# A hybrid decoder layer in float32: buffers, step order and one more block by seven products in gate/up

## The chip, the core and the metric

The kernel runs on one core of a Trainium2 chip, as one program. The metric is the device time of one execution in microseconds (us); lower is better. The core has five engines that run side by side and wait for each other by semaphores: TensorE (PE, matrix products; its weight loads are shown as PEld), VectorE (DVE), ScalarE (ACT), GpSimd (POOL) and SyncE (SP, which here issues the loads). Sixteen DMA engines move data between the chip's main memory and the core's on-chip memory, which has 128 partitions.

## The reference

One decoder layer on 256 tokens of width 2048, all in float32: attention of two head groups with an output projection, and then a gated feed-forward part of inner width 8192 with a causal convolution over three tokens.

```python
def layer(x):
    h = rms_norm(x, attn_pre_g)
    mix = attention_of_both_head_groups(h @ w_qkv)         # 16 heads of 128
    x = x + rms_norm(mix @ w_o, attn_post_g)
    h = rms_norm(x, ffn_pre_g)
    g = h @ w_gate                                         # 256 x 8192
    u = h @ w_up
    gp = pad(g, two tokens of zeros in front)
    g = conv_b + sum(gp[j:j + 256] * conv_w[j] for j in range(3))
    y = (gelu_tanh(g) * u) @ w_down                        # 256 x 2048
    return x + rms_norm(y, ffn_post_g)
```

## The kernel before

**Exact products from short numbers.** A float32 operand is split into a high part, which ScalarE makes by a cast (`slot_high`, line 906), and a low part, which VectorE makes by subtracting the high part (`slot_low`, line 1572). Three matmuls, low by high, high by low and high by high, stand for one product of float32 matrices. The weights come from main memory by 512 KB loads into *stages*; high and low parts go into *slots* (`w_hi`, `w_lo`). A unit is 1,024 columns of a stage or slot.

**Stages of the program.** First the four quads of query, key and value projections with attention between them, then the output projection, then the first 512 columns of gate and up by a plain loop (`F_UNITS`, sixteen units), and from there on a list of *blocks*. Fifteen groups of eight blocks do the rest of gate and up, 512 columns of both in a group (`F_GROUPS`, `D0 = 120` blocks). Two passes of 32 blocks follow for the down projection. Every engine walks the same list: SP loads, ScalarE casts, VectorE subtracts, TensorE multiplies.

**Seven products for eight.** A block is a product of a 2 x 2 arrangement of 128 x 128 row tiles by 2 x 2 weight tiles of 512 columns. A plain block (`plain_block`, line 2092) takes eight tile products, 24 matmuls. A block whose place in the group is in `F_SUMMED` takes seven (`summed_block`, lines 2073 to 2075), 21 matmuls, by the scheme of Strassen and Winograd. For it VectorE forms sums of weight tiles (`weight_sum_13`, `weight_sum_2`, `weight_sum_4`, lines 1583, 1590, 1596) into `scratch` and `factors`, and four slots, not two, are cast and subtracted (the first with half the columns). The sums of the rows are made once, during the sixteen units ahead of the list (`normed_sums`, `normed_sum_low`, at `SUMS_AT`), and kept in `h_sums`. The four joint products of a group collect in banks of their own; behind the group's block 7 ScalarE takes the first out (`take_first_product`) and VectorE adds the four up (`joint_products`); in the next group's block 0 VectorE adds TensorE's other sums (`add_rows`, line 1650), for which it waits for the last block of the group before.

**Gating, one group behind.** While a group of products runs, the group before it is finished in `gating_steps`, called after each unit `n` (0 to 15) of a plain block: ScalarE scales rows; VectorE turns the gate rows in blocks of 32 x 32 (`turn_gate`) and later the up rows (`turn_up`, line 1451); GpSimd moves the turned quadrants by 16 small copies each (line 1076); ScalarE applies the last convolution tap (`conv_tap_2`, line 856), VectorE the other two (line 1470); ScalarE applies gelu (`ffn_gelu`, line 863); VectorE multiplies by the up rows into `aT` (`gated_rows`, line 1491). The order is set by these lines:

```python
        GATE_ADD_AT, UP_ADD_AT, ACT_SCALE_AT, GATE_TURN_AT, UP_TURN_AT = 1, 2, 3, 3, 7
        CONV_AT, GATED_AT, ACT_GELU_AT = (10, 11, 13), 15, 14
```

A number n belongs to unit n % 2 of block n // 2; a step at n stands behind that unit's cast or subtraction.

**Buffers.** Gate and up have four stages and four slots: a load waits (`wait_for_unit`, on `s_lo`) until the unit four before it has its low part, and a cast waits (on `s_used`) until TensorE has used the unit four before it. In the down passes two more of each come in. The 80 KB arena in which the last slots lie fills up from below with `aT`, 4 KB a partition for each gate/up group. The gain rows of the last normalization (`ffn_g`, 8 KB a partition) are loaded ahead of the list and read near the end.

Of the kernel before, what the change touches and what calls it, by code (L numbers as in the profile page):

```python
# [52 lines left out]
D0 = F_GROUPS * CHUNK_UNITS  # L53
F_SUMMED = (2, 4)
SUMMED = ((8, 10, 13, 15, 17, 20, 22, 25, 27, 29), (4, 6, 9, 11, 14, 16, 19, 21, 24, 27))
SLOTS = 6
STAGES = 6
A_SLOTS = 6
WIDE_STAGE_FROM = 3
KEYS = 3 * P  # L60
SCALE = float(DH) ** -0.5
# [44 lines left out]
def layer_kernel(nc, x, positions, attn_pre_g, w_qkv, moba_dil_g, w_o, attn_post_g, ffn_pre_g,  # L106
                 w_gate, w_up, conv, w_down, ffn_post_g, identity, score_mask, key_count,
                 rope_cols, out):
    with ExitStack() as ctx:
        def sb(name, shape, dt=F32):  # L110
            return ctx.enter_context(nc.sbuf_tensor(name, shape, dt))

        def sem(name):
            return ctx.enter_context(nc.semaphore(name))
# [22 lines left out]
        post_g = sb("post_g", [P, D])  # L137
        h_sums = nc.alloc_sbuf_tensor_at("h_sums", [P, len(F_SUMMED), 2, 2, SEQ], F32R, offset=post_at)
        ffn_g = sb("ffn_g", [P, D])
        cols = sb("cols", [P, 3 * KT])  # L140
        conv_c = sb("conv_c", [P, 4, FT])
# [67 lines left out]
        for s in range(RING, SLOTS):  # L209
            w_hi.append(place(f"w_hi{s}", [P, UNIT], F32R, at=(64 + 8 * (s - RING)) * KIB))  # L210
            w_lo.append(place(f"w_lo{s}", [P, UNIT], F32R))
        BLOCKS = SEQ // QUADRANT
        gate_F = gate_rows_f.rearrange("p t (f c) -> p (t f c)", f=CT).rearrange(
# [38 lines left out]
        Q_BANK, V_BANK, WARM_BANK, S_BANK, O_BANK = 0, 2, 5, 6, 7  # L252
        SUMS_AT = tuple(10 + 2 * x for x in range(len(F_SUMMED)))
        GATE_ADD_AT, UP_ADD_AT, ACT_SCALE_AT, GATE_TURN_AT, UP_TURN_AT = 1, 2, 3, 3, 7
        CONV_AT, GATED_AT, ACT_GELU_AT = (10, 11, 13), 15, 14
        PAIR = 2 * P
# [35 lines left out]
        s_ffn_g = sem("ffn_gain_rows_loaded")  # L292
        s_stage = [sem(f"stage_full{s}") for s in range(STAGES)]
        s_hi = sem("w_hi_ready")
# [124 lines left out]
        def resid_done(c, t):  # L419
# [3 lines left out]
                  + [(F_GROUPS + p, q) for p in range(PASSES) for q in range(PAIRS)])  # L423
        SUMS = (F_SUMMED,) * F_GROUPS + SUMMED
        FIRSTS = [blocks.index((G, 0)) for G in range(len(SUMS))]
# [9 lines left out]
        slot_of, slot_free, first_slot, last_slot, entry, entry_block = [], [], [], [], [], []  # L435
        in_turn = [(s, BASE - RING + s + 1) for s in range(RING)]
        for g in range(len(blocks)):
            if g == WIDE_FROM:
                in_turn = [(s, 0) for s in range(RING, SLOTS)] + in_turn
            first_slot.append(len(slot_of))  # L440
            for v in range(first_slot[g], first_slot[g] + (4 if is_summed(g) else 2)):
                s, free = in_turn.pop(0)
                slot_of.append(s)
                slot_free.append(free)
                in_turn.append((s, BASE + v + 1))
            last_slot.append(len(slot_of) - 1)
# [17 lines left out]
        stages_in_turn = [(s, s - RING) for s in range(RING)]  # L464
        loads = [BASE // RING] * RING + [0] * (STAGES - RING)
        for u in range(2 * len(blocks)):
            if u == 2 * (D0 + WIDE_STAGE_FROM):
                stages_in_turn = [(s, None) for s in range(RING, STAGES)] + stages_in_turn
# [11 lines left out]
        def pair_stage(g):  # L480

            s = stage_of[2 * g]
            return (stage_all[:, s * UNIT:(s + 2) * UNIT] if s < RING
                    else stage_wide[:, (s - RING) * UNIT:(s - RING + 2) * UNIT])
# [37 lines left out]
        def _(sp):  # L522
# [70 lines left out]
            load_ffn(0)  # L593
            sp.dma_start(ffn_g[:, :], ffn_post_g.to_broadcast((P, D))).then_inc(s_ffn_g, 16)
            def wait_for_unit(u):

                if stage_before[u] is None:
                    sp.wait_ge(s_used, block_used(D0 - 1))
                else:
                    sp.wait_ge(s_lo, unit_taken(stage_before[u]))  # L600

            for g, (G, q) in enumerate(blocks):
                if g < D0:
                    wait_for_unit(2 * g)
# [22 lines left out]
        def _(act):  # L627
# [216 lines left out]
            def normed_sum_high(x):  # L844

                act.wait_ge(s_y_out, OUT_CHUNKS * TT)
                act.wait_ge(s_h_sum, 4 * (x + 1))
                nc.scalar.copy(h_sums[:, x, 0, :, :], h_sum).then_inc(s_h_sum_hi, 1)

# [97 lines left out]
            for g, (G, q) in enumerate(blocks):  # L947
# [9 lines left out]
                else:  # L957
                    for j in range(2):
                        unit_high(g, j)
                        if G <= F_GROUPS:  # L960
                            gating_steps(G, 2 * q + j)
                if g - 3 in ENDS:
                    take_first_product(ENDS.index(g - 3))
                if g == D0 + PAIRS + 3:
# [132 lines left out]
        def _(dve):  # L1097
# [417 lines left out]
            def normed_sum_low(x):  # L1515

                dve.wait_ge(s_h_sum_hi, x + 1)
                nc.vector.tensor_tensor(h_sums[:, x, 1, :, :], h_sum, h_sums[:, x, 0, :, :].bitcast(F32),
                                        ALU.subtract).then_inc(s_h_sum_lo, 1)
# [164 lines left out]
            for g, (G, q) in enumerate(blocks):  # L1684
# [61 lines left out]
        def _(pe):  # L1746
# [318 lines left out]
            def summed_rows_of(g, part):  # L2065

                q = blocks[g][1]
                return h_sums[:, F_SUMMED.index(q), part, :, :] if g < D0 else (a_hi, a_lo)[part](entry[g] + 1)

# [138 lines left out]
```

## Time and profile before

| | us |
|---|---|
| median of 3 runs | 1432.68 (1432.63 to 1433.73) |
| the profiled execution's own time | 1432.29 |
| its span, first to last instruction | 1430.5 |
| TensorE busy | 1413.1 (99%) |
| VectorE busy | 1239.6 (87%) |
| ScalarE busy | 822.3 (57%) |
| GpSimd busy | 359.3 (25%) |

In the profile a line of a view has an engine, a line of the kernel, the operation, the tile written and the tiles read, and a count. "Busy" is the time in which an instruction of the group runs. Matmuls are pipelined: each is shown as 0.39 us though one starts every 0.23, so the start times tell the rate. The same holds, less strongly, for VectorE: a low part lasts 1.22 us and the next starts after 1.14. In square brackets at a row's end stands how long the engine sat idle before it, and what ended that. Times count from the span's start.

### The profile page before, as it was taken

How to read it: one execution, taken by the hardware profiler on the slowest of the kernel's cores; microseconds unless marked ns; L12 is line 12 of the kernel's file. 1: busy time of each engine (PE TensorE's matmuls, PEld its weight loads, DVE VectorE, ACT ScalarE, POOL GpSimd, SP SyncE). 2: the span in 40 equal slices, each digit the busy share in tenths (PEclk: the TensorE clock that was granted, in tenths of full speed). 3: DMA queues.
4: the chain of work that ended last, by engine and by line, in shares of the span. 5: the costliest groups of instructions: out<-in, count | busy, mean ns of one | idle time of the engine just before them, and what ended most of it. 6: DMA issues, size and time to landing. Idle time of an engine off the chain costs nothing.

```text
span 1430.5 us, 18897 instructions
## 1 busy us (share of the span) xinstructions
PE 1413.1 (99%) x6502; PEld 1170.6 (82%) x6502; DVE 1239.6 (87%) x1867; ACT 822.3 (57%) x1082; POOL 359.3 (25%) x609
## 2 busy tenths in 40 slices
PE   9999999999999999999999999999999999999997
PEld 9888888888878788877888888888787888888886
DVE  6857678965586899999999999999998999999997
ACT  7455545554574655665655655655655666766663
POOL 0701020720003224443324443234443000000000
PEclk9999999999999999999999999999999999999999
DMA  8765666555666667767667767677768666666662
GB/s 267 219 186 154 193 189 187 166 163 178 176 186 207 211 214 227 235 208 225 211 215 230 235 210 226 213 222 220 235 209 266 196 200 214 197 207 208 204 214 96
DMA packets 149706, 293.75 MB, mean 205 GB/s; under 512 B 17232, under 2 KB 30832, under 8 KB 149360
## 3 DMA queue, kind: packets, MB, share of 16 engines
q1 hardware_dynamic: 132416, 274.71, 61.1%
q0 software_dynamic: 16384, 16.81, 4.3%
q8 instruction: 49, 0.80, 0.2%
q10 hardware_dynamic: 816, 1.09, 0.2%
q14 instruction: 41, 0.34, 0.1%
HBM read 273.67 MB, written 2.10 MB: 193 GB/s over the span
## 4 chain that ended last, share of the span: by engine, by line
PE 54%; DVE 26%; DMA 13%; issue 4%; ACT 2%; SPq 1%; DVEq 0%; POOL 0%; ACTq 0%; POOLq 0%
PE psum L2092 17%; DMA stage<-in_w_up 13%; DVE w_lo L1572 11%; PE psum L1865 7%; PE psum L1869 7%; PE psum L1867 7%; PE psum L1832 3%; DVE scratch L1583 2%; PE psum L2073 2%; PE psum L2074 2%; PE psum L2075 2%; DVE act_g L1470 2%; PE psum L1836 2%; DVE factors L1590 2%; DVE factors L1596 2%
## 5 line engine op out<-in xcount | busy, mean ns | idle before, releaser
L2092 PE MATMUL psum<-w_hi,hT 128*128 128x512 f32 x2112 | 575.3, 389 | 4.3 <-DVE w_lo L1572 4.1
L2092 PEld LDWEIGHTS psum<-w_hi,hT 128*128 128x128 f32 x2112 | 395.5, 188 | 90.2 <-issue 8.3
L906 ACT CAST w_hi<-stage 128x1024 fp32r<-128x1024 f32 (+1 forms) x326 | 312.9, 989 | 228.4 <-DMA stage<-in_w_up 132.8
L1572 DVE TENSOR_TENSOR w_lo<-stage,w_hi 128x1024 fp32r<-128x1024 f32 (+1 forms) x326 | 365.2, 1145 | 46.3 <-ACT w_hi L906 46.1
L2092 PE MATMUL psum<-w_lo,hT 128*128 128x512 f32 x1056 | 325.2, 389 | 0.0
L1104 DVE TENSOR_TENSOR w_lo<-stage,w_hi 128x1024 fp32r<-128x1024 f32 x141 | 175.6, 1250 | 89.6 <-ACT w_hi L638 88.6
L638 ACT CAST w_hi<-stage 128x1024 fp32r<-128x1024 f32 x141 | 147.8, 1050 | 179.4 <-PE psum L1869 143.0
L2092 PEld LDWEIGHTS psum<-w_lo,hT 128*128 128x128 f32 x1056 | 198.2, 188 | 41.3
L1076 POOL DMA_DIRECT2D gate_rows_f<-gate_T x256 | 135.2, 537 | 377.2 <-DVE gate_T L1451 323.2
L1076 POOL DMA_DIRECT2D up_rows_f<-up_T x256 | 135.0, 536 | 48.7 <-DVE up_T L1451 39.7
L1865 PE MATMUL psum<-w_hi,hT 128*128 128x512 f32 x312 | 124.9, 400 | 0.0
L1869 PE MATMUL psum<-w_hi,hT 128*128 128x512 f32 x312 | 121.8, 390 | 0.0
L1867 PE MATMUL psum<-w_lo,hT 128*128 128x512 f32 x312 | 121.7, 390 | 0.0
L2073 PE MATMUL psum<-w_hi,hT 128*128 128x512 f32 x246 | 97.6, 397 | 2.7 <-DVE w_lo L1572 2.4
L1064 POOL TENSOR_TENSOR rms_row<-var,minus_half 128x1 f32<-128x1 f32 x4 | 2.6, 645 | 372.6 <-DVE var L1154 367.1
L2074 PE MATMUL psum<-w_lo,hT 128*128 128x512 f32 x246 | 95.8, 390 | 0.0
L2075 PE MATMUL psum<-w_hi,hT 128*128 128x512 f32 x246 | 95.8, 389 | 0.0
L906 ACT CAST w_hi<-factors 128x1024 fp32r<-128x1024 f32 x50 | 52.6, 1052 | 45.4 <-PE psum L2092 45.1
L1470 DVE SCALAR_TENSOR_TENSOR act_g<-gate_rows_f,conv_c,act_g 128x248 f32<-128x248 f32 (+3 forms) x256 | 70.1, 347 | 0.0
L1869 PEld LDWEIGHTS psum<-w_hi,hT 128*128 128x128 f32 x312 | 58.6, 188 | 12.5
L1865 PEld LDWEIGHTS psum<-w_hi,hT 128*128 128x128 f32 x312 | 58.6, 188 | 12.1 <-DVE hT L1133 0.3
L1867 PEld LDWEIGHTS psum<-w_lo,hT 128*128 128x128 f32 x312 | 58.7, 188 | 11.7
(227 smaller groups left out, 2071.7 us busy)
## 6 DMA issues: line engine op xcount, KB each, us to landing
stage<-in_w_gate SPq DMA_DIRECT2D x128, 512.0 KB, 4.1
stage<-in_w_up SPq DMA_DIRECT2D x128, 512.0 KB, 5.1
stage<-in_w_qkv SPq DMA_DIRECT2D x93, 512.0 KB, 3.8
stage<-in_w_down SPq DMA_DIRECT2D x86, 512.0 KB, 4.7
stage_wide<-in_w_down SPq DMA_DIRECT2D x42, 512.0 KB, 4.7
stage<-in_w_o SPq DMA_DIRECT2D x32, 512.0 KB, 3.9
gate_rows_f<-gate_T POOLq DMA_DIRECT2D x256, 32.0 KB, 3.8
up_rows_f<-up_T POOLq DMA_DIRECT2D x256, 32.0 KB, 3.6
```

What stands on the lines that cost most here:

```text
L638: nc.scalar.copy(w_hi[s][:, :], stage[s][:, :]).then_inc(s_hi, 1)
L906: nc.scalar.copy(w_hi[slot_of[v]][:, 0:width], src).then_inc(s_hi, 1)
L1076: nc.gpsimd.dma_start(dst[b * QUADRANT:(b + 1) * QUADRANT, a::P // QUADRANT, :, :], src[a * QUADRANT:(a + 1) * QUADRANT, b, :, :, :]).then ...
L1104: nc.vector.tensor_tensor(w_lo[s][:, :], stage[s][:, :], w_hi[s][:, :].bitcast(F32), ALU.subtract).then_inc(s_lo, 1)
L1572: nc.vector.tensor_tensor(w_lo[slot_of[v]][:, 0:width], src, w_hi[slot_of[v]][:, 0:width].bitcast(F32), ALU.subtract).then_inc(s_lo, 1)
L1865: nc.tensor.matmul(o, lo[:, k, ts], w_hi[s][:, w], start=(k == 0), stop=False, skip_group_check=True)
L1867: nc.tensor.matmul(o, hi[:, k, ts], w_lo[s][:, w], start=False, stop=False, skip_group_check=True)
L1869: ins = nc.tensor.matmul(o, hi[:, k, ts], w_hi[s][:, w], start=False, stop=last and kk == 1, skip_group_check=True)
L2073: nc.tensor.matmul(o, lo, w_hi[w][:, cs], start=start, stop=False, skip_group_check=True)
L2074: nc.tensor.matmul(o, hi, w_lo[w][:, cs], start=False, stop=False, skip_group_check=True)
L2075: return nc.tensor.matmul(o, hi, w_hi[w][:, cs], start=False, stop=False, skip_group_check=True)
L2092: ins = nc.tensor.matmul(c_bank(G, t, c), a[:, j, ROWS[t]], w[slot_of[v]][:, COLS[c]], start=(q == 0 and j == 0 and n == 0), stop=False, s ...
```

## The change

- `F_SUMMED` goes from blocks 2 and 4 to blocks 2 and 5, and a third, block 3, in groups 0 to 10 (`EARLY_GROUPS = 11`). The sums of rows for the third lie in `h_sums_early`, in the arena, where `aT` of group 11 comes later.
- Gate and up get two more slots (48 to 64 KB of the arena, until `aT` reaches them: one retires at group 14, the other at group 12) and two more stages (where `ffn_g` lies, until the down passes have wide stages). `ffn_g` is loaded at block 16 of the first down pass.
- The gating steps move: both convolution steps behind unit 9 (ScalarE) and 9 and 12 (VectorE), the up turn behind unit 8, the product behind unit 14, where ScalarE's gelu is.
- The joint products are taken behind block 7 as before, which is now two blocks after the last such block.
- The product waits from group 11 on for TensorE's last block of the group before.

```diff
-F_SUMMED = (2, 4)
+F_SUMMED = (2, 5, 3)
+EARLY_GROUPS, LATE_SUMS = 11, 2
...
+EARLY_SLOTS, EARLY_STAGES = (SLOTS, SLOTS + 1), (STAGES, STAGES + 1)
+RETIRED_AT = (14, 12)
...
-        h_sums = nc.alloc_sbuf_tensor_at("h_sums", [P, len(F_SUMMED), 2, 2, SEQ], F32R, offset=post_at)
+        h_sums = nc.alloc_sbuf_tensor_at("h_sums", [P, LATE_SUMS, 2, 2, SEQ], F32R, offset=post_at)
+        ffn_g_at = (nc.sbuf_base + 31) // 32 * 32
         ffn_g = sb("ffn_g", [P, D])
+        stage_early = nc.alloc_sbuf_tensor_at("stage_early", [P, len(EARLY_STAGES) * UNIT], F32, offset=ffn_g_at)
+        stage += [stage_early[:, s * UNIT:(s + 1) * UNIT] for s in range(len(EARLY_STAGES))]
...
+        h_sums_early = place("h_sums_early", [P, 1, 2, 2, SEQ], F32R, at=44 * KIB)
...
+        for s in range(len(EARLY_SLOTS)):
+            w_hi.append(place(f"w_hi_early{s}", [P, UNIT], F32R, at=(56 - 8 * s) * KIB))
+            w_lo.append(place(f"w_lo_early{s}", [P, UNIT], F32R))
...
-        SUMS_AT = tuple(10 + 2 * x for x in range(len(F_SUMMED)))
-        GATE_ADD_AT, UP_ADD_AT, ACT_SCALE_AT, GATE_TURN_AT, UP_TURN_AT = 1, 2, 3, 3, 7
-        CONV_AT, GATED_AT, ACT_GELU_AT = (10, 11, 13), 15, 14
+        SUMS_AT = tuple(9 + 2 * x for x in range(len(F_SUMMED)))
+        GATE_ADD_AT, UP_ADD_AT, ACT_SCALE_AT, GATE_TURN_AT, UP_TURN_AT = 1, 2, 3, 3, 8
+        CONV_AT, GATED_AT, ACT_GELU_AT = (9, 9, 12), 14, 14
...
-        SUMS = (F_SUMMED,) * F_GROUPS + SUMMED
+        SUMS = (tuple(sorted(F_SUMMED)),) * EARLY_GROUPS \
+            + (tuple(sorted(F_SUMMED[:LATE_SUMS])),) * (F_GROUPS - EARLY_GROUPS) + SUMMED
+        JOINT_AT = tuple(min(FIRST + SUM[-1] + 3, FIRST + CHUNK_UNITS - 1) if G < F_GROUPS else FIRST + SUM[-1] + 3
+                         for G, (FIRST, SUM) in enumerate(zip(
+                             [blocks.index((G, 0)) for G in range(len(SUMS))], SUMS)))
...
-        in_turn = [(s, BASE - RING + s + 1) for s in range(RING)]
+        in_turn = [(s, 0) for s in EARLY_SLOTS] + [(s, BASE - RING + s + 1) for s in range(RING)]
         for g in range(len(blocks)):
+            for s, G in zip(EARLY_SLOTS, RETIRED_AT):
+                if blocks[g] == (G, 0):
+                    in_turn = [turn for turn in in_turn if turn[0] != s]
...
-            sp.dma_start(ffn_g[:, :], ffn_post_g.to_broadcast((P, D))).then_inc(s_ffn_g, 16)
...
             for g, (G, q) in enumerate(blocks):
+                if g == D0 + PAIRS // 2:
+                    for u in EARLY_LEFT:
+                        sp.wait_ge(s_lo, unit_taken(u))
+                    sp.dma_start(ffn_g[:, :], ffn_post_g.to_broadcast((P, D))).then_inc(s_ffn_g, 16)
...
                 dve.wait_ge(s_gelu, i + 1)
+                if i >= EARLY_GROUPS:
+                    dve.wait_ge(s_used, block_used(LASTS[i - 1]))
...
-                if g - 3 in ENDS:
-                    joint_products(ENDS.index(g - 3))
+                if g in JOINT_AT:
+                    joint_products(JOINT_AT.index(g))
```

VectorE in a middle group, from behind the gate turn on, before: `scratch` and `factors` hold the sums of weights of the block at hand, and one such block (seven rows) is followed by a plain one.

```order
L1583 TENSOR_TENSOR scratch<-stage 128x1024
L1590 TENSOR_TENSOR factors<-stage,scratch 128x512
L1596 TENSOR_TENSOR factors<-stage,factors 128x512
L1572 TENSOR_TENSOR w_lo<-stage,w_hi 128x512
L1572 TENSOR_TENSOR w_lo<-stage,w_hi 128x1024
L1572 TENSOR_TENSOR w_lo<-scratch,w_hi 128x1024
L1572 TENSOR_TENSOR w_lo<-factors,w_hi 128x1024
L1572 TENSOR_TENSOR w_lo<-stage,w_hi 128x1024 x2
L1451 STREAM_TRANSPOSE up_T<-up_rows_f 128x4x128 x2
```

VectorE at the same place in a group with three, after the change (`stage_early`, `w_hi_early` and `w_lo_early` are the new stages and slots).

```order
L1606 TENSOR_TENSOR w_lo<-stage,w_hi 128x1024
L1606 TENSOR_TENSOR w_lo_early_85<-scratch,w_hi_early_84 128x1024
L1606 TENSOR_TENSOR w_lo_early_87<-factors,w_hi_early_86 128x1024
L1617 TENSOR_TENSOR scratch<-stage_early 128x1024
L1624 TENSOR_TENSOR factors<-stage_early,scratch 128x512
L1630 TENSOR_TENSOR factors<-stage_early,factors 128x512
L1606 TENSOR_TENSOR w_lo<-stage_early,w_hi 128x512
L1606 TENSOR_TENSOR w_lo<-stage_early,w_hi 128x1024
L1606 TENSOR_TENSOR w_lo<-scratch,w_hi 128x1024
L1606 TENSOR_TENSOR w_lo<-factors,w_hi 128x1024
L1606 TENSOR_TENSOR w_lo_early_85<-stage,w_hi_early_84 128x1024
L1483 STREAM_TRANSPOSE up_T<-up_rows_f 128x4x128 x2
```

The plain block's two low parts behind the first such block have become seven rows of a second one, and the up turn stands inside the plain block behind it.

ScalarE in a middle group, around the convolution step and gelu (`act_g`), before.

```order
L906 CAST w_hi<-factors 128x1024
L906 CAST w_hi<-stage 128x1024
L856 ACTIVATE act_g<-gate_rows_f,conv_c 128x8x32 x4
L906 CAST w_hi<-stage 128x1024 x4
L863 ACTIVATE act_g<-act_g 128x1024
L906 CAST w_hi<-stage 128x1024
L932 COPY gate_rows_f<-psum 128x512
```

The same place after the change.

```order
L938 CAST w_hi<-stage 128x1024 x2
L886 ACTIVATE act_g<-gate_rows_f,conv_c 128x8x32 x4
L938 CAST w_hi<-stage_early 128x512
L938 CAST w_hi<-stage_early 128x1024
L938 CAST w_hi_early_84<-scratch 128x1024
L938 CAST w_hi_early_86<-factors 128x1024
L938 CAST w_hi<-stage 128x1024 x3
L893 ACTIVATE act_g<-act_g 128x1024
L938 CAST w_hi<-stage 128x1024
L964 COPY gate_rows_f<-psum 128x512
```

The convolution step stood between the two casts of a plain block and now stands behind both of them, ahead of a block by seven products; gelu keeps its place between the casts of block 7.

## Rows read from the trace of the kernel before

**Rows 1.** The page: busy us by engine, share of the span, instructions.

```profile
PE 1413.1 (99%) x6502; PEld 1170.6 (82%) x6502; DVE 1239.6 (87%) x1867; ACT 822.3 (57%) x1082; POOL 359.3 (25%) x609
```

**Rows 2.** Busy time by stretch: length, PE, PEld, DVE, ACT, POOL, clock, DMA, GB/s.

```profile
438.00:1128.00 690.00, 683.74 (x2989) 558.52 (x2988) 632.44 (x876) 406.81 (x486) 261.54 (x496) 1.00 0.71 221
...
480.08:1080.84 600.76, 595.51 (x2601) 485.71 (x2600) 558.75 (x771) 353.63 (x422) 236.23 (x448) 1.00 0.71 221
```

**Rows 3.** TensorE's timeline: starts of groups 0, 1 and 15, and of blocks.

```profile
441.62 0.62 PE L2092 MATMUL psum<-w_hi,hT 128*128 128x512 f32 x2
...
485.43 0.70 PE L2092 MATMUL psum<-w_hi,hT 128*128 128x512 f32 x2 [1.48 <-DVE w_lo L1572]
...
711.21 0.39 PE L2073 MATMUL psum<-w_hi,hT 128*128 128x512 f32 x1
...
715.97 0.62 PE L2092 MATMUL psum<-w_hi,hT 128*128 128x512 f32 x2
...
721.40 0.39 PE L2073 MATMUL psum<-w_hi,hT 128*128 128x512 f32 x1
...
1086.78 0.70 PE L2092 MATMUL psum<-w_hi,hT 128*128 128x512 f32 x2 [1.00 <-DVE w_lo L1572]
```

**Rows 4.** Waits of VectorE and ScalarE, 480 to 1080 us: total, times, longest.

```profile
DVE w_lo L1572 <- ACT w_hi L906: 30.6, 33, 2.1
DVE scratch L1583 <- DMA stage<-in_w_up: 8.6, 15, 1.9
...
ACT w_hi L906 <- DMA stage<-in_w_up: 118.9, 38, 4.5
```

**Rows 5.** VectorE's timeline in one group: start, duration, operation.

```profile
701.09 1.28 DVE L1650 TENSOR_TENSOR gate_rows_f<-psum,gate_rows_f 128x512 f32<-128x512 f32 x2
...
707.06 1.22 DVE L1583 TENSOR_TENSOR scratch<-stage 128x1024 f32<-128x1024 f32 x1
...
713.69 2.35 DVE L1572 TENSOR_TENSOR w_lo<-stage,w_hi 128x1024 fp32r<-128x1024 f32 x2
715.96 1.30 DVE L1451 STREAM_TRANSPOSE up_T<-up_rows_f 128x512 f32<-128x512 f32 x2
...
727.94 2.20 DVE L1470 SCALAR_TENSOR_TENSOR act_g<-gate_rows_f,conv_c,act_g 128x248 f32<-128x248 f32 x8
```

**Rows 6.** The same group: VectorE's three waits, and ScalarE's convolution step and gelu.

```profile
717.66 1.22 DVE L1583 TENSOR_TENSOR scratch<-stage 128x1024 f32<-128x1024 f32 x1 [0.40 <-DMA stage<-in_w_up]
...
726.80 1.22 DVE L1572 TENSOR_TENSOR w_lo<-stage,w_hi 128x1024 fp32r<-128x1024 f32 x1 [1.32 <-ACT w_hi L906]
...
736.58 1.23 DVE L1572 TENSOR_TENSOR w_lo<-stage,w_hi 128x1024 fp32r<-128x1024 f32 x1 [0.88 <-ACT w_hi L906]
...
723.75 2.08 ACT L856 ACTIVATE act_g<-gate_rows_f,conv_c 128x256 f32<-128x256 f32 x4
...
734.55 1.06 ACT L863 ACTIVATE act_g<-act_g 128x1024 f32<-128x1024 f32 x1
```

**Rows 7.** GpSimd's sixteen moves, and the page's DMA issues: KB each, us to landing.

```profile
707.35 8.45 POOL L1076 DMA_DIRECT2D gate_rows_f<-gate_T  x16 [24.20 <-DVE gate_T L1451]
...
stage<-in_w_up SPq DMA_DIRECT2D x128, 512.0 KB, 5.1
...
gate_rows_f<-gate_T POOLq DMA_DIRECT2D x256, 32.0 KB, 3.8
```

**Rows 8.** VectorE's timeline ahead of group 0: a sum of rows, the first low parts.

```profile
418.51 0.68 DVE L1501 TENSOR_TENSOR factors<-hT 128x512 f32<-128x512 f32 x1
...
420.17 1.22 DVE L1104 TENSOR_TENSOR w_lo<-stage,w_hi 128x1024 fp32r<-128x1024 f32 x1
...
438.67 2.36 DVE L1572 TENSOR_TENSOR w_lo<-stage,w_hi 128x1024 fp32r<-128x1024 f32 x2 [5.37 <-ACT w_hi L906]
```

**Rows 9.** Waits from 1128 to 1420 us (down), and the gain load's time to landing.

```profile
ACT w_hi L906 <- DMA stage_wide<-in_w_down: 2.4, 2, 2.3
...
ffn_g<-in_ffn_post_g SPq DMA_DIRECT2D x1, 1024.0 KB, 7.3
```

More of the change, by code:

```diff
@@ L211, in layer_kernel, with h_sums_of @@
             w_lo.append(place(f"w_lo{s}", [P, UNIT], F32R))
+        h_sums_early = place("h_sums_early", [P, 1, 2, 2, SEQ], F32R, at=44 * KIB)
+        def h_sums_of(x):
+            return h_sums[:, x, :, :, :] if x < LATE_SUMS else h_sums_early[:, x - LATE_SUMS, :, :, :]
+        for s in range(len(EARLY_SLOTS)):
+            w_hi.append(place(f"w_hi_early{s}", [P, UNIT], F32R, at=(56 - 8 * s) * KIB))
+            w_lo.append(place(f"w_lo_early{s}", [P, UNIT], F32R))
         BLOCKS = SEQ // QUADRANT
@@ L292, in layer_kernel @@
         s_ffn_g = sem("ffn_gain_rows_loaded")
-        s_stage = [sem(f"stage_full{s}") for s in range(STAGES)]
+        s_stage = [sem(f"stage_full{s}") for s in range(STAGES + len(EARLY_STAGES))]
         s_hi = sem("w_hi_ready")
@@ L463, in layer_kernel @@
         stage_of, stage_before, loads_of = [], [], []
-        stages_in_turn = [(s, s - RING) for s in range(RING)]
-        loads = [BASE // RING] * RING + [0] * (STAGES - RING)
+        stages_in_turn = [(s, None) for s in EARLY_STAGES] + [(s, s - RING) for s in range(RING)]
+        loads = [BASE // RING] * RING + [0] * (STAGES - RING + len(EARLY_STAGES))
         for u in range(2 * len(blocks)):
             if u == 2 * (D0 + WIDE_STAGE_FROM):
-                stages_in_turn = [(s, None) for s in range(RING, STAGES)] + stages_in_turn
+                EARLY_LEFT = [before for s, before in stages_in_turn if s in EARLY_STAGES]
+                stages_in_turn = ([(s, None) for s in range(RING, STAGES)]
+                                  + [turn for turn in stages_in_turn if turn[0] not in EARLY_STAGES])
             s, before = stages_in_turn.pop(0)
@@ L482, in pair_stage @@
             s = stage_of[2 * g]
+            if s >= STAGES:
+                return stage_early[:, :]
             return (stage_all[:, s * UNIT:(s + 2) * UNIT] if s < RING
@@ L593, in _ @@
             load_ffn(0)
-            sp.dma_start(ffn_g[:, :], ffn_post_g.to_broadcast((P, D))).then_inc(s_ffn_g, 16)
             def wait_for_unit(u):
                 if stage_before[u] is None:
-                    sp.wait_ge(s_used, block_used(D0 - 1))
+                    if stage_of[u] < STAGES:
+                        sp.wait_ge(s_used, block_used(D0 - 1))
                 else:
@@ L847, in normed_sum_high @@
                 act.wait_ge(s_h_sum, 4 * (x + 1))
-                nc.scalar.copy(h_sums[:, x, 0, :, :], h_sum).then_inc(s_h_sum_hi, 1)
+                nc.scalar.copy(h_sums_of(x)[:, 0, :, :], h_sum).then_inc(s_h_sum_hi, 1)
             def conv_tap_2(i):
@@ L903, in slot_high @@
                     act.wait_ge(s_used, slot_free[v])
+                elif slot_of[v] in EARLY_SLOTS:
+                    act.wait_ge(s_resid, resid_done(OUT_CHUNKS - 1, TT - 1))
                 else:
@@ L961, in _ @@
                             gating_steps(G, 2 * q + j)
-                if g - 3 in ENDS:
-                    take_first_product(ENDS.index(g - 3))
+                if g in JOINT_AT:
+                    take_first_product(JOINT_AT.index(g))
                 if g == D0 + PAIRS + 3:
@@ L1517, in normed_sum_low @@
                 dve.wait_ge(s_h_sum_hi, x + 1)
-                nc.vector.tensor_tensor(h_sums[:, x, 1, :, :], h_sum, h_sums[:, x, 0, :, :].bitcast(F32),
+                nc.vector.tensor_tensor(h_sums_of(x)[:, 1, :, :], h_sum, h_sums_of(x)[:, 0, :, :].bitcast(F32),
                                         ALU.subtract).then_inc(s_h_sum_lo, 1)
@@ L1703, in _ @@
                             gating_steps(G, 2 * q + j)
-                if g - 3 in ENDS:
-                    joint_products(ENDS.index(g - 3))
+                if g in JOINT_AT:
+                    joint_products(JOINT_AT.index(g))
                 if g == D0 + PAIRS + 2:
@@ L2067, in summed_rows_of @@
                 q = blocks[g][1]
-                return h_sums[:, F_SUMMED.index(q), part, :, :] if g < D0 else (a_hi, a_lo)[part](entry[g] + 1)
+                return h_sums_of(F_SUMMED.index(q))[:, part, :, :] if g < D0 else (a_hi, a_lo)[part](entry[g] + 1)
             def rows_product(o, rows, g, w, cs, j, ts, start):
```

## The prediction

> **What bounds the kernel now.** I read the page first, then the table by stretches, then the timelines of TensorE and VectorE in one group, then the waits. The page [rows 1] shows TensorE busy for 99% of the span, which invites the reading that every matmul saved is time saved. The same page has VectorE at 87% of the whole span; in gate/up alone it is 632.44 of 690 us, 92% [rows 2]. So the question is how much room VectorE has there.
>
> The stretch of fourteen gate/up groups [rows 2] lasts 600.76 us, 42.91 a group. In it TensorE is busy 595.51 (42.5 a group), VectorE 558.75 (39.91), ScalarE 353.63 (25.3). By the starts of TensorE's groups [rows 3], the first group takes 485.43 - 441.62 = 43.81 us and the next fourteen (1086.78 - 485.43) / 14 = 42.95 each. A plain block starts at 715.97 and the next block at 721.40: 5.43 us for 24 matmuls. A block by seven products runs from 711.21 to 715.97: 4.76 us for 21. TensorE alone therefore needs 6 x 5.43 + 2 x 4.76 = 42.10 a group, and 0.85 of each group is lost to waiting.
>
> VectorE's waits [rows 4] are 30.6 us for ScalarE's high parts and 8.6 for loads, 39.2 in fourteen groups, 2.80 a group. What it has to do without any wait is 42.95 - 2.80 = 40.15 a group, against TensorE's 42.10. The two engines are 2 us apart.
>
> The Trainium skill (Perfetto Trace Analysis, Identifying the Most-Contended Engine) says that matmul busy time tells little of the distance to the limit, and that weight-load busy time is to be compared with the other engines' occupancy. In [rows 2] the weight loads are 485.71 of 600.76 us (81%) and VectorE is 93%. By that rule VectorE is the most contended engine here, and cutting three matmuls gives nothing. By the matmul share it would be TensorE, which is the rival below that ends faster. The sums that follow use neither share.
>
> **The third block by seven products, groups 0 to 10.** TensorE saves 5.43 - 4.76 = 0.67 us a group and needs 5 x 5.43 + 3 x 4.76 = 41.43. VectorE pays. In [rows 5] its work for one such block, three sums and four low parts, starts at 707.06 and ends where the next plain block's low parts start, 713.69: 6.63 us. A plain block's two low parts take 715.96 - 713.69 = 2.27. So the third block adds 4.36, and VectorE needs 40.15 + 4.36 = 44.51 a group. That is more than TensorE's 41.43 and more than today's whole period of 42.95. No buffer can hide it: at the start of each group VectorE's adding of the last products waits for TensorE's last block of the group before, so it can't carry a lead of more than one block over, and each of these groups must last as long as VectorE's work in it. ScalarE gains a cast of 512 columns and one of 1,024, about 1.7 us on 25.3, and has room in 44.
>
> **What the slots, stages and moved steps give back.** The 2.80 us of waits sit at three places of a group [rows 6]: 0.40 for a load before the second such block, 1.32 behind ScalarE's conv step (2.08 us, which stood between the two casts of block 5), and 0.88 behind gelu (between the two casts of block 7). The third pair of stages lets a load be issued one block earlier. That is at least 4.47 us on VectorE (block 6: two low parts, 2.27, and a tap, 2.20 [rows 5]) against 5.1 to landing [rows 7], on top of the lead that exists, so the first wait goes. The conv step now stands behind both casts of block 4, and VectorE's tap follows it tile by tile at the same rate (2.20 against 2.08): the second goes. Gelu (1.06) now has two low parts (2.27) between VectorE's last tap and its product: the third goes.
>
> What could be late next: GpSimd's moves. From the gate turn to the tap GpSimd needs 8.45 to issue and 3.8 to land, 12.3; VectorE does 2 x 6.63 + 2.27 + 1.30 = 16.8 in that time. From the up turn to the product it is the same 12.3 for GpSimd against half of 2.27, then 2.20, 6.63, 2.27, 2.20 and half of 2.27, 15.6 [rows 5, 7]. Casts wait for slots: with six, a cast waits for the unit six before, and TensorE, which then starves, is no more than some three units behind VectorE. The joint products wait for block 5, not 4, when VectorE stands at the end of block 7; while TensorE trails by less than two blocks this costs nothing. I find no new wait, and take 0.2 us a group for small ones. The bounds are 2.80 (all stay) and -0.20 (the unlisted gaps, 42.91 - 39.91 - 2.80, go too).
>
> So groups 1 to 10: 44.51 + 0.20 - 42.95 = +1.76 each, **+17.6**.
>
> **Group 0** has no products to add and no gate to turn, so VectorE needs 44.51 - 2 x 1.28 - 1.30 = 40.65 [rows 5], under TensorE's 41.43. Today VectorE waits 5.37 us at its start [rows 8], for casts of a first block whose slots and loads now lie in idle memory; that lead is more than the 1.48 us by which TensorE is late at the group's end [rows 3]. The group goes from 43.81 to 41.43: **-2.4** (bound: 0).
>
> **Groups 11 to 14** keep two such blocks. VectorE's 40.15 stays under 42.10, so they can win between 0 and 0.85 each; slots and stages shrink on the way (six, then five, then four slots). I take half, 0.45: **-1.8**.
>
> **Edits at nothing.** The third sum of normed rows costs VectorE 420.17 - 418.51 = 1.66 us and one more subtraction like the 0.68 there [rows 8], 2.3 once, ahead of the idle 5.37; without that cover it is +2.3. The load of the final gain leaves the head of the gate/up queue on SP for the middle of the first down pass, behind waits long met; in the whole down stage ScalarE waits 2.4 us for loads, so there is a lead to take it from; if its 1 MB delayed a block in full it would cost its 7.3 to landing [rows 9]. The added wait of the product in groups 11 to 14, with joint products and all later low parts queued behind it, is for TensorE's previous group, seven blocks earlier.
>
> **The sum.** 17.6 - 2.4 - 1.8 = +13.4 us. The profiled execution took 1432.29 (span 1430.5), so 1445.7; its distance to the median of 1432.68 is 0.4, so I forecast **1446** for the median.
>
> **Rivals.**
> - *VectorE bound, but half the old waits stay* (back-to-back such blocks delay ScalarE's casts or use up loads): 10 x (44.51 + 1.40 - 42.95) - 2.4 = +27, 1460. For it: ScalarE's casts wait 118.9 us for loads today [rows 4]. Against: each of the three waits has a named cause that moves. With all waits kept it would be +41, 1474.
> - *Faster: TensorE stays the bound*, because VectorE's third block fits its idle time. Place: gate/up, groups 0 to 10. Price: 11 x 41.43 + 4 x 42.10 = 624 against 645.2 today, -21, so 1412. It decides from the point where the third block costs VectorE no more than 41.43 - 40.15 = 1.3 us. Against it: 4.36 measured, and the low parts of all blocks last the same wherever they stand. For it: only TensorE's 99%.
> - *No change*: the gains of 4.2 meet ten groups at +0.4, which wants a VectorE group of 43.4, 1.1 less than the rows give.
>
> **How the numbers follow.** The forecast has 0.72, the half-wait rival 0.17, faster 0.07, no change 0.04. The forecast's own spread: with no waits and no unlisted gaps, 10 x 1.36 - 2.4 - 3.4 = +7.8, 1440; the half-wait rival ends at 1460. Outside 1440 to 1460 lie the faster rival, most of no change and the upper part of the waits, together about 0.2. A measurement of this kernel can tell about 0.2%, 2.9 us, from no change. Faster 0.07, same 0.04, slower 0.89.
>
> **What would show it.** Right: in the early groups VectorE is busy over 44 us a group with hardly a wait, starts of TensorE's groups lie 44.5 to 45 us apart, TensorE shows 2 to 3 us of idle time a group released by VectorE's low parts at the second of the adjacent blocks, and its first group lasts 41.5. Groups 11 to 14 go to 42.1 to 42.9. The granted clock stays 1.00, as it did over today's gaps of up to 1.48 us [rows 3]. Wrong: periods below 43 with three such blocks mean that VectorE's work is not what [rows 5] say; over 46, a wait that I haven't found; a changed down stage would mean that the gain load or the retired buffers matter.

## The result

| | us |
|---|---|
| kernel before, median | 1432.81 (1432.63 to 1433.73, 4 runs) |
| changed kernel, median | 1443.41 (1442.22 to 1445.38, 4 runs) |
| ratio | 1.0074, 95% interval 1.0057 to 1.0091 |
| profiled execution of the changed kernel | 1442.22, span 1440.4 |

The change makes the kernel slower by 10.6 us, where 13 were forecast. It saves TensorE 33 matmuls and loses more than it saves. Two of its parts are worth having alone: with the new slots and stages but without the third block and the moved steps the kernel takes 1421.2 us, less than both (ratio to before 0.9912, 0.9896 to 0.9929), and 1420.5 with two steps a little later (0.991, 0.9894 to 0.9927).

### The profile page after: what moved, and what is told of

Same layout as the page of the kernel before. It is cut to its first block, busy times and chain, and to the rows that moved or that the text cites. A ratio compares the mean times of both kernels' runs of the same rounds, so it can differ in the third digit from the quotient of the medians.

```text
span 1440.4 us, 18950 instructions
## 1 busy us (share of the span) xinstructions
PE 1410.8 (98%) x6469; PEld 1163.8 (81%) x6469; DVE 1283.4 (89%) x1928; ACT 839.3 (58%) x1105; POOL 358.5 (25%) x609
## 4 chain that ended last, share of the span: by engine, by line
PE 77%; DVE 19%; issue 2%; POOL 1%; ACT 1%; DMA 0%; DVEq 0%; POOLq 0%
PE psum L2126 33%; PE psum L1899 7%; PE psum L1903 7%; PE psum L1901 7%; DVE w_lo L1606 6%; PE psum L2107 5%; PE psum L2109 4%; PE psum L2108 4%; PE psum L1866 3%; DVE w_lo_early L1606 3%; DVE scratch L1617 3%; DVE act_g L1502 2%; PE psum L1870 2%; DVE factors L1624 2%; DVE factors L1630 1%
## 5 line engine op out<-in xcount | busy, mean ns | idle before, releaser
L2126 PE MATMUL psum<-w_hi,hT 128*128 128x512 f32 x1552 | 424.2, 389 | 0.0
L2126 PEld LDWEIGHTS psum<-w_hi,hT 128*128 128x128 f32 x1552 | 291.3, 188 | 60.5
L1606 DVE TENSOR_TENSOR w_lo<-stage,w_hi 128x1024 fp32r<-128x1024 f32 (+1 forms) x212 | 236.5, 1138 | 6.5 <-ACT w_hi L938 6.3
L2126 PE MATMUL psum<-w_lo,hT 128*128 128x512 f32 x776 | 238.9, 389 | 0.0
L938 ACT CAST w_hi<-stage 128x1024 fp32r<-128x1024 f32 (+1 forms) x212 | 202.4, 983 | 58.0 <-PE psum L2126 37.9
L2126 PEld LDWEIGHTS psum<-w_lo,hT 128*128 128x128 f32 x776 | 145.7, 188 | 30.2
L1899 PE MATMUL psum<-w_hi,hT 128*128 128x512 f32 x312 | 124.9, 400 | 0.0
L1903 PE MATMUL psum<-w_hi,hT 128*128 128x512 f32 x312 | 121.8, 390 | 0.0
L1901 PE MATMUL psum<-w_lo,hT 128*128 128x512 f32 x312 | 121.7, 390 | 0.0
L2107 PE MATMUL psum<-w_hi,hT 128*128 128x512 f32 x241 | 96.6, 401 | 11.9 <-DVE w_lo L1606 11.9
L2126 PE MATMUL psum<-w_hi_early,hT 128*128 128x512 f32 x384 | 106.8, 389 | 0.0
L2108 PE MATMUL psum<-w_lo,hT 128*128 128x512 f32 x241 | 93.9, 390 | 0.0
L2109 PE MATMUL psum<-w_hi,hT 128*128 128x512 f32 x241 | 93.9, 389 | 0.0
L2126 PEld LDWEIGHTS psum<-w_hi_early,hT 128*128 128x128 f32 x384 | 72.1, 188 | 15.0
L2107 PEld LDWEIGHTS psum<-w_hi,hT 128*128 128x128 f32 x241 | 45.2, 187 | 31.4 <-DVE w_lo L1606 23.0
L1903 PEld LDWEIGHTS psum<-w_hi,hT 128*128 128x128 f32 x312 | 58.6, 188 | 12.6
```

Of the source, the lines that this page charges most:

```text
L1606: nc.vector.tensor_tensor(w_lo[slot_of[v]][:, 0:width], src, w_hi[slot_of[v]][:, 0:width].bitcast(F32), ALU.subtract).then_inc(s_lo, 1)
L1899: nc.tensor.matmul(o, lo[:, k, ts], w_hi[s][:, w], start=(k == 0), stop=False, skip_group_check=True)
L1901: nc.tensor.matmul(o, hi[:, k, ts], w_lo[s][:, w], start=False, stop=False, skip_group_check=True)
L1903: ins = nc.tensor.matmul(o, hi[:, k, ts], w_hi[s][:, w], start=False, stop=last and kk == 1, skip_group_check=True)
L2107: nc.tensor.matmul(o, lo, w_hi[w][:, cs], start=start, stop=False, skip_group_check=True)
L2108: nc.tensor.matmul(o, hi, w_lo[w][:, cs], start=False, stop=False, skip_group_check=True)
```

## The profile after

The page of the changed kernel, first section (busy us, share, instructions), answers [rows 1].

```profile
PE 1410.8 (98%) x6469; PEld 1163.8 (81%) x6469; DVE 1283.4 (89%) x1928; ACT 839.3 (58%) x1105; POOL 358.5 (25%) x609
```

TensorE is shown busy 2.3 us less (33 matmuls at one every 0.23 us would be 7.5) and VectorE 43.8 us more, 11 times 4.0 with the third sum of rows included. The table by stretches, over nine groups with three blocks by seven products (columns as in [rows 2]), then over four with two:

```profile
520.13:920.78 400.65, 383.93 (x1649) 306.38 (x1648) 394.24 (x542) 239.54 (x289) 151.46 (x288) 1.00 0.68 213
920.78:1090.53 169.75, 169.04 (x745) 139.34 (x744) 158.46 (x222) 101.81 (x121) 67.30 (x128) 1.00 0.73 226
```

In the first stretch a group lasts 44.52 us, VectorE is busy 43.80 of it and TensorE 42.66; TensorE's idle time is 16.7 us, where fourteen groups had 5.3 before [rows 2]. In the second a group lasts 42.44 and TensorE is busy 169.04 of 169.75. So with three such blocks TensorE no longer sets the period, and where the third block ends it does again.

The waits of VectorE, then of TensorE, in the first stretch (total, times, longest) answer [rows 4]:

```profile
DVE gate_rows_f L1684 <- PE psum L2126: 3.6, 9, 0.4
```

```profile
PE psum L2107 <- DVE w_lo L1606: 11.2, 24, 1.2
PE psum L2107 <- DVE w_lo_early L1606: 5.6, 12, 1.2
```

Of VectorE's waits for casts and loads, 2.80 us a group before, nothing is left. In their place stands one wait that was not there: 0.4 us in each group, where VectorE adds up the sums of the group before and TensorE's last block isn't done. TensorE in turn waits four times a group for VectorE's low parts, always at line 2107, where it takes up a new slot: for the first and the second slot of block 3, and of block 5.

VectorE's timeline of one such group, from its adding of the sums to the next, answers [rows 5, 6]; rows between are left out.

```profile
750.42 1.29 DVE L1684 TENSOR_TENSOR gate_rows_f<-psum,gate_rows_f 128x512 f32<-128x512 f32 x2 [0.43 <-PE psum L2126]
...
756.31 1.18 DVE L1617 TENSOR_TENSOR scratch<-stage 128x1024 f32<-128x1024 f32 x1
...
762.99 1.23 DVE L1617 TENSOR_TENSOR scratch<-stage 128x1024 f32<-128x1024 f32 x1
...
769.59 1.22 DVE L1606 TENSOR_TENSOR w_lo<-stage_early,w_hi 128x1024 fp32r<-128x1024 f32 x1
...
777.75 1.82 DVE L1606 TENSOR_TENSOR w_lo_early<-stage,w_hi_early 128x512 fp32r<-128x512 f32 x2
...
794.92 1.29 DVE L1684 TENSOR_TENSOR gate_rows_f<-psum,gate_rows_f 128x512 f32<-128x512 f32 x2 [0.39 <-PE psum L2126]
```

Blocks 2 and 3 cost VectorE 6.68 and 6.60 us. Its row at 777.75 is the first two low parts of block 5, and TensorE's timeline shows what they release:

```profile
778.49 0.50 PE L2107 MATMUL psum<-w_hi_early,hT 128*128 128x512 f32 x1 [1.21 <-DVE w_lo_early L1606]
...
779.62 0.50 PE L2107 MATMUL psum<-w_hi_early,hT 128*128 128x512 f32 x1 [0.16 <-DVE w_lo_early L1606]
```

From 779.62 on TensorE never stops until its block 7 is done, and VectorE waits for that at 794.92. This is a **loop**: VectorE works from its adding to the second low part of block 5 (750.42 to 779.6, 29.2 us); TensorE does the rest of block 5 and blocks 6 and 7 (15.3 us); then VectorE may add again. 29.2 + 15.3 = 44.5. VectorE's own work in a group is 0.4 shorter than the loop, TensorE's some 3 (41.43 by the forecast's count).

By the times at which VectorE begins to add (before: 486.33 in group 1, 914.90 in group 11, 1087.69 in group 15; after: 483.29, 928.45, 1098.38) the 9.9 us between the spans are: group 0, -3.0; groups 1 to 10, 445.16 for 428.57, +16.6; groups 11 to 14, 169.93 for 172.79, -2.9; the rest, -0.8. Of the last four groups three last 42.16 and group 11 lasts 43.46: there GpSimd's moves came late, and ScalarE's convolution step waited for them.

```profile
949.38 2.08 ACT L886 ACTIVATE act_g<-gate_rows_f,conv_c 128x256 f32<-128x256 f32 x4 [6.89 <-DMA gate_rows_f<-gate_T]
```

## The experiments

Two theories are put against each other. *Loop*: a group with three blocks lasts as long as VectorE's work up to block 5 and TensorE's behind it. *VectorE alone*: it lasts as long as VectorE's work, wherever that stands. A third is that TensorE is still the bound.

**Two blocks instead of three, all else as changed.**

```diff
-F_SUMMED = (2, 5, 3)
-EARLY_GROUPS, LATE_SUMS = 11, 2
+F_SUMMED = (2, 5)
+EARLY_GROUPS, LATE_SUMS = 0, 2
...
```

> The change with its slots, stages and moved steps, but two blocks by seven products (2 and 5) in all fifteen gate/up groups. If the third block's VectorE work is what costs the time, the early groups fall from 44.5 us to TensorE's 42.1 to 42.5 and the whole to 1421 (1418 to 1426), below both kernels. If the new slots, stages or the new order of steps cost the time themselves, it stays above 1433.

1424.98 us, ratio to before 0.9944 (0.9928 to 0.9961). The third block is what costs the time; buffers and steps together gain 8. Twelve of the fourteen groups behind the first last 42.16 us, TensorE's own 42.1. Two last 2.34 and 4.66 longer, and the timelines of GpSimd and ScalarE show why for the first:

```profile
619.52 8.41 POOL L1108 DMA_DIRECT2D gate_rows_f<-gate_T  x16 [25.30 <-issue]
627.97 8.42 POOL L1108 DMA_DIRECT2D up_rows_f<-up_T  x16
```

```profile
632.52 2.08 ACT L886 ACTIVATE act_g<-gate_rows_f,conv_c 128x256 f32<-128x256 f32 x4 [7.94 <-DMA gate_rows_f<-gate_T]
```

The gate rows were turned at 616.5; GpSimd began to move them 3.0 us later, and the convolution step, which the change puts a unit earlier, waited for the moves. In group 11 it waited 8.95 us, and in the others 0.8 to 4.8 without a cost to the period. VectorE's waits from 520 to 920 us are for TensorE and for that step; no cast and no load is among them:

```profile
DVE gate_rows_f L1684 <- PE psum L2126: 20.1, 10, 2.5
DVE act_g L1502 <- ACT act_g L886: 6.2, 4, 4.4
```

**Three blocks, but the old four slots and four stages.**

```diff
-EARLY_SLOTS, EARLY_STAGES = (SLOTS, SLOTS + 1), (STAGES, STAGES + 1)
-RETIRED_AT = (14, 12)
+EARLY_SLOTS, EARLY_STAGES = (), ()
+RETIRED_AT = ()
...
```

> The change with three blocks in eleven groups and its moved steps, but with four slots and four stages in gate/up. If the buffers took away waits of VectorE, these come back: 0.5 to 2.5 us a group, 1448 to 1470. Rival: where VectorE is the bound the buffers are of no use, and the time stays at 1443 to 1446.

1460.06 us, 16.7 above the changed kernel. The buffers do matter, but less in the early groups than I expected, and more around them. A stretch of ten of its groups, the last of them group 11, which has two blocks:

```profile
525.43:977.49 452.06, 426.73 (x1835) 341.28 (x1834) 436.46 (x596) 269.26 (x319) 168.75 (x320) 1.00 0.67 210
```

45.2 a group (groups 1 to 10 by VectorE's adding: 45.2 too), 0.7 over the loop, is at the lower edge of what was expected: VectorE again waits for casts, 6.9 us from 520 to 920. VectorE begins group 1's adding at 488.16 and not at 483.29, and the last four groups last 43.6 to 45.0, where the changed kernel's last 42.5 on average.

**Three matmuls more in a group, at two places.** In front, at the head of block 2:

```diff
+                if start and G < EARLY_GROUPS:
+                    rows_product(p_bank(G, 0), rows_of, g, d, left, 0, t0, True)
                 rows_product(p_bank(G, 0), rows_of, g, d, left, 0, t0, start).then_inc(s_used, 1)
```

> The change with three matmuls more in groups 0 to 10, at the head of block 2 (a product that is made twice and started anew): TensorE gets back what the third block saved. Loop theory (a group lasts as long as VectorE's work to block 5 and then TensorE's blocks 5 to 7): TensorE idles at blocks 3 and 5 anyway, so only group 0 pays, 0 to +1 us, 1443 to 1444.5. VectorE-alone theory: the same. TensorE bound: 11 x 0.68 = +7.5, 1451.

1443.9 us, 0.5 more than the changed kernel and within the spread of either. Behind, at the end of block 7:

```diff
+                    if G < EARLY_GROUPS and q == CHUNK_UNITS - 1 and j == 1:
+                        ins = rows_product(c_bank(G, 0, 0), rows_of, g, slot_of[v], COLS[0], j, ROWS[0], False)
                     ins.then_inc(s_used, 1)
```

> The change with three matmuls more in groups 0 to 10, at the end of block 7 (one tile product is added in twice, so the sums are not the layer's). Loop theory: behind block 5 TensorE's products are on the path that sets a group's length, so each group pays 0.68 us, +7.5 in all, 1451. VectorE-alone theory: TensorE has over 2 us of idle time a group, so 0 to +1, 1444. TensorE bound: +7.5, as in the loop theory; the run with the same matmuls in front tells these two apart.

1450.7 us, 7.3 more. The same three matmuls are free in one place and cost 0.67 us a group in the other. VectorE's wait where it adds, in the two runs (520 to 920 us, nine groups each):

```profile
DVE gate_rows_f L1684 <- PE psum L2126: 3.5, 9, 0.4
```

```profile
DVE gate_rows_f L1684 <- PE psum L2109: 9.7, 9, 1.1
```

In front nothing changes; behind, the wait grows from 0.4 to 1.1, by the 0.68 of the matmuls. The run in front refutes "TensorE is the bound", the run behind "VectorE alone".

**One microsecond less for VectorE, at two places.** In front, in block 3:

```diff
-                nc.vector.tensor_tensor(w_sum_of(g)[1][:, 0:CHUNK], quarters(g)[:, 3, :], w_sum_of(g)[0][:, 0:CHUNK],
+                w = 32 if g < D0 and blocks[g][1] == 3 else CHUNK
+                nc.vector.tensor_tensor(w_sum_of(g)[1][:, 0:w], quarters(g)[:, 3, 0:w], w_sum_of(g)[0][:, 0:w],
...
```

> The change, but in block 3 of groups 0 to 10 the second and third sum of weight tiles have 32 columns, not 512 (the rest of these sums is left out, so the products of that block are not the layer's). VectorE loses 2 x 480 columns, 1.0 us a group, ahead of block 5. Loop theory and VectorE-alone theory: the period falls from 44.5 to 43.5, 10 groups, 1433.4 (1432 to 1435). If VectorE's work weren't what sets the period: 1443.

1436.3 us (10 runs), 7.1 less, not 10. In its profile the groups last 43.50, one less than 44.5, as expected, but group 4 lasts 45.97 and group 11 44.14: GpSimd's moves begin late there, as above, and ScalarE's convolution step waits 4.2 and 7.6 us for them, since what VectorE gains makes the margin for them smaller. Behind, in the adding of the joint products:

```diff
-                u1, u2, u3, u4 = y_of(G, 0, 0), y_of(G, 1, 1), y_of(G, 1, 0), y_of(G, 0, 1)
-                nc.vector.tensor_tensor(u2, p_bank(G, 2)[:, :], u1, ALU.add).then_inc(s_joint, 1)
+                w = CHUNK // 2 if G < EARLY_GROUPS else CHUNK
+                u1, u2, u3, u4 = (y_of(G, t, c)[:, 0:w] for t, c in ((0, 0), (1, 1), (1, 0), (0, 1)))
+                nc.vector.tensor_tensor(u2, p_bank(G, 2)[:, 0:w], u1, ALU.add).then_inc(s_joint, 1)
...
```

> The change, but the four additions of the joint products behind block 7 of groups 0 to 10 have 256 columns, not 512 (the other half of them is left out, so the sums are not the layer's). VectorE loses 4 x 256 columns, 1.07 us a group, behind block 5. Loop theory: VectorE reaches its wait for TensorE's last block earlier and waits longer, 0 in all, 1443 (1442 to 1445), and its wait there grows from 0.4 to 1.5 us. VectorE-alone theory: 10 x 1.07 less, 1432.7.

1444.28 us, no change: a group lasts 44.51, as in the changed kernel, and the wait took up all that VectorE lost:

```profile
DVE gate_rows_f L1685 <- PE psum L2127: 13.2, 9, 1.5
```

13.2 / 9 = 1.47 where it was 0.40. With the pair of matmul runs this settles the loop.

**The buffers alone**: blocks 2 and 4 and the old order of steps, with six slots and stages.

```diff
-F_SUMMED = (2, 5, 3)
-EARLY_GROUPS, LATE_SUMS = 11, 2
+F_SUMMED = (2, 4)
+EARLY_GROUPS, LATE_SUMS = 0, 2
...
-        GATE_ADD_AT, UP_ADD_AT, ACT_SCALE_AT, GATE_TURN_AT, UP_TURN_AT = 1, 2, 3, 3, 8
-        CONV_AT, GATED_AT, ACT_GELU_AT = (9, 9, 12), 14, 14
+        GATE_ADD_AT, UP_ADD_AT, ACT_SCALE_AT, GATE_TURN_AT, UP_TURN_AT = 1, 2, 3, 3, 7
+        CONV_AT, GATED_AT, ACT_GELU_AT = (10, 11, 13), 15, 14
...
```

It keeps the change's small edits: the late load of the gain rows, the product's added wait, and the sums of rows a unit earlier.

> The kernel before (blocks 2 and 4 by seven products in all groups, its order of steps) with the change's six slots and six stages in gate/up. In the run with two blocks and the moved steps, thirteen of the groups lasted 42.16 us, TensorE's own 42.1, and two lasted 44.5 and 46.8, where GpSimd began the gate moves some 3 us late and ScalarE's convolution step, now a unit or two earlier, waited up to 7.9 us for them. If the buffers alone take VectorE's old waits away from the path, every group lasts 42.2 and the whole 1418 (1416 to 1421). If the moved steps were needed for that, VectorE's waits behind ScalarE's convolution step and gelu, 2.2 us a group, keep it at 1425 or above.

1421.22 us, ratio 0.9912: 0.2 above the range expected, and faster than with the moved steps. Three groups by stretches:

```profile
484.17:610.65 126.48, 126.48 (x559) 104.73 (x558) 118.92 (x166) 75.36 (x90) 50.45 (x96) 1.00 0.72 223
```

TensorE is busy 126.48 of 126.48 us: nothing is left but its own 42.16 a group. VectorE still waits for casts (8.4 + 2.8 us from 520 to 920), in every group 0.93 behind gelu (0.88 before [rows 6]), but with two more units of lead this no longer reaches TensorE. Behind the convolution step, where a group waited 1.32 before, only group 4 waits, 2.83, for its moves come late. In an ordinary group the low parts behind the convolution step and behind gelu read:

```profile
718.41 2.36 DVE L1606 TENSOR_TENSOR w_lo<-stage,w_hi 128x1024 fp32r<-128x1024 f32 x2
...
729.31 1.23 DVE L1606 TENSOR_TENSOR w_lo_early<-stage,w_hi_early 128x1024 fp32r<-128x1024 f32 x1 [0.93 <-ACT w_hi_early L938]
```

Group 4 lasts 43.7, and so does group 14.

**The moved steps alone**: blocks 2 and 5 and the new order, with four slots and stages (the edits of the first two runs together).

> Two blocks by seven products (2 and 5) and the moved steps of the change, with four slots and four stages. If the buffers do the work and the steps little, it stays within 5 us of the kernel before, 1428 to 1438; if the moved steps take the waits away by themselves, it comes near the run with both, 1425.

1442.32 us, ratio 1.0068 (1.0051 to 1.0085): slower than before by 9, which neither expectation had. Its fourteen groups, and the waits of VectorE and ScalarE from 520 to 920:

```profile
484.09:1097.71 613.62, 600.46 (x2608) 486.65 (x2607) 557.90 (x771) 357.27 (x424) 236.25 (x448) 1.00 0.70 216
```

```profile
DVE w_lo L1606 <- ACT w_hi L938: 32.4, 30, 3.1
...
ACT w_hi L938 <- DMA stage<-in_w_up: 56.1, 20, 3.6
```

43.83 a group against 42.95. VectorE waits longer for casts, 32.4 us in 400 where it was 19.5 before, and ScalarE still waits for loads, 56.1 where it was 73.8. Which of the moves does it, blocks 2 and 5 for 2 and 4 or the steps, was not taken apart.

**Later taps**, on the kernel with the buffers alone.

```diff
-        CONV_AT, GATED_AT, ACT_GELU_AT = (10, 11, 13), 15, 14
+        CONV_AT, GATED_AT, ACT_GELU_AT = (11, 12, 13), 15, 14
```

> As the run with the buffers alone (blocks 2 and 4, six slots and stages), with ScalarE's convolution step behind unit 11, not 10, and VectorE's first tap behind unit 12, not 11. In that run twelve groups lasted 42.16 us and two or three about 1.5 more, where GpSimd's moves came late. If that lateness is all that is left in gate/up, this gives back up to 3 us, 1418 to 1421. If the later taps delay gelu and the product, it is slower than 1421.

1420.5 us, the fastest of all, though within the spread of the run with the buffers alone. GpSimd begins group 4's moves as late as ever, at 619.71, and the group now lasts 42.16:

```profile
610.72 1.29 DVE L1684 TENSOR_TENSOR gate_rows_f<-psum,gate_rows_f 128x512 f32<-128x512 f32 x2 [0.86 <-PE psum L2126]
...
652.88 1.29 DVE L1684 TENSOR_TENSOR gate_rows_f<-psum,gate_rows_f 128x512 f32<-128x512 f32 x2 [0.88 <-PE psum L2126]
```

Group 14 still lasts 43.8, though its convolution step no longer waits for moves. So not all that is left there is GpSimd's lateness.

**Three blocks with VectorE relieved**: as the shortening in front, and the low parts of both sums as well.

```diff
-                        slot_low(first_slot[g] + 2 + n, w_sum_of(g)[n])
+                        w = 32 if g < D0 and blocks[g][1] == 3 else UNIT
+                        slot_low(first_slot[g] + 2 + n, w_sum_of(g)[n][:, 0:w], w)
```

> The change (three blocks), but in block 3 of groups 0 to 10 the second and third sum of weight tiles and the low parts of both sums have 32 columns (the rest is left out, so the products of that block are not the layer's): VectorE loses 3.07 us a group ahead of block 5. Loop theory: the loop falls from 44.5 to 41.45, TensorE's own 41.5 is reached, the third block's saving shows, groups 1 to 10 last 41.5 and the whole is 1413 (1411 to 1417), below the run with two blocks. If something else than VectorE's work keeps three blocks from paying (casts, loads, slots), it stays above 1421.

1424.48 us, a miss of 11. The groups last 42.15, not 41.5, and this is 6.5 of it. Group 4 lasts 46.48, 4.3 more, and group 11 44.45: their moves come late and the convolution step waits 4.8 and 7.9 us for them. VectorE's and ScalarE's timelines show what took the place of the work:

```profile
756.48 0.18 DVE L1606 TENSOR_TENSOR w_lo<-factors,w_hi 128x32 fp32r<-128x32 f32 x1
757.28 1.23 DVE L1606 TENSOR_TENSOR w_lo<-stage_early,w_hi 128x1024 fp32r<-128x1024 f32 x1 [0.62 <-ACT w_hi L938]
```

```profile
755.25 1.04 ACT L938 CAST w_hi<-factors 128x1024 fp32r<-128x1024 f32 x1
756.21 1.99 ACT L938 CAST w_hi<-stage_early 128x1024 fp32r<-128x1024 f32 x2
```

ScalarE's casts of the four slots come one behind the other and VectorE, quicker now, waits 0.62 us for the next block's. The loop lost 3.07 and got 0.62 back, 44.5 - 3.07 + 0.62 = 42.1; no run takes the casts away, so this rests on the timeline. Even with two thirds of its cost left out, the third block only draws level with two.

## Why the prediction was right, and where it was off

- **TensorE 0.67 us less a group.** Right in size (the three matmuls behind block 7 cost 0.67 each time), and of no use in groups 1 to 10, as forecast.
- **VectorE at 44.51 a group.** The period is 44.52. The sum came out right for a reason that is only nearly right: VectorE's own work is 44.1, and the rest is the 0.4 that it waits for TensorE's last block. The forecast took VectorE's work 0.4 too high and left this wait out; that the two cancel is luck. I had said that each group lasts as long as VectorE's work; the runs show that it lasts as long as the loop through TensorE's blocks 5 to 7. The sentence that no buffer can hide it stands, since the loop closes in every group.
- **Old waits gone, 0.2 of new ones.** The waits for casts and loads are gone to the last tenth. The 0.2 allowed for new ones was too much: a group was to last 44.71 and lasts 44.52. This is 1.9 of the distance between +13.4 and the 9.9 of the profiled spans. By their own times before (42.86 a group, where the forecast took the mean of 42.95) groups 1 to 10 became 1.66 longer each.
- **Which part took them away.** I named a cause for each of the three waits and credited the moved steps with two. With two blocks this holds for one: the buffers alone take away the wait behind the convolution step as well as the one for a load, and only the one behind gelu (0.93) needs the moved steps; it is gone in the run with two blocks and costs nothing where it stays. The moved steps without buffers make things worse. No run has three blocks with the buffers and the old order, so what the moved steps are worth there is not shown.
- **Group 0, -2.4.** By VectorE's adding it is -3.0. By TensorE, for which the forecast was made, it is -2.45: from block 2 of group 0 to block 2 of group 1 it took 43.93 before (452.50 to 496.43) and takes 41.48 (452.49 to 493.97).
- **Groups 11 to 14, -0.45 each.** They give 0.47 each against the mean of 42.95, and 0.7 against their own 43.2 before. Without GpSimd's late moves in group 11, which lost 1.3, it would be 0.3 more. I had worked out the margin of the moves (16.8 us of VectorE's work against 12.3) for groups with three blocks only. With two it is 16.8 - 4.36 = 12.4, hardly a margin, and the convolution step of these groups waited for the moves.
- **Edits at nothing.** The third sum of rows and the late load of the gain rows cost nothing that shows: TensorE's group 0 begins at 441.61, as before, and the part behind group 14 is 0.8 shorter. The added wait of the product does not appear among VectorE's waits.
- **Rivals.** TensorE as the bound is refuted by the three matmuls in front (0.5 us where 7.5 were expected). The half-wait rival is refuted by the waits themselves. The rival of no change wanted 43.4 of VectorE's work in a group; it was 44.1, and the interval of the ratio (1.0057 to 1.0091) leaves 1 out.
- **The signs.** TensorE idles 1.9 us a group, a little under the 2 to 3 forecast, and for the most part not at the second of the adjacent blocks (block 3, 0.5) but at block 5 (1.4).
- The rule of the Trainium skill (Perfetto Trace Analysis, Identifying the Most-Contended Engine) pointed at the right engine, VectorE. That cutting three matmuls gives nothing holds in front of block 5, where three more cost 0.5 us in all; behind it three more cost their full time, 7.3 us.

## What to carry to other kernels

Before work is moved from the busiest engine to another, add up what the other engine has to do in one period, not its share of the span: 40 of 43 us has no room for 4.4. Where two engines hand over to each other once per period, look whether the period is a loop through both. In this kernel it is, and a microsecond counts or not by which side of the hand-over it stands on; the same work put in at two places shows it in two runs. Try buffers by themselves before they are spent on something: here they were worth 12 us alone, and the third block ate them and more.

## What was not expected of the hardware

GpSimd begins its moves late at the same four places of its program in all twelve traces: the gate moves of groups 4 and 11 and the up moves of groups 7 and 14, with "issue" as the cause, that is with nothing in the profile that it waits for. The kernel before, the changed one and the one with the buffers alone show it for group 4:

```profile
623.79 8.44 POOL L1076 DMA_DIRECT2D gate_rows_f<-gate_T  x16 [27.27 <-issue]
```

```profile
625.84 8.41 POOL L1108 DMA_DIRECT2D gate_rows_f<-gate_T  x16 [23.21 <-issue]
```

```profile
619.64 8.41 POOL L1108 DMA_DIRECT2D gate_rows_f<-gate_T  x16 [26.43 <-issue]
```

The places lie three and a half groups, 112 moves, apart. In the run with two blocks the moves of group 4 started 3.0 us behind the end of the turn that releases them (616.50 to 619.52); in an ordinary group, that of [rows 7], it is 0.3 (the turn ends at 707.06, the moves start at 707.35). No run was made on its cause, which stays open. Before, the convolution step of groups 4 and 11 began behind the moves and did not wait. With the buffers alone, which bring the step forward in time, group 4 lasted 1.6 us longer and the next one 0.6 shorter; where the step was moved forward in the order too, it was up to 4.7 us a group.
